# More expert weight blocks loaded ahead, and the last expert pair returned to its tokens by a matrix product

### What is the reference?

```python
def hierarchical_moe(h, w_rg, b_rg, w_re, b_re, w_gate, w_up, w_down):
    ...
    e_w, e_idx = lax.top_k(jax.nn.softmax(e_sel, axis=-1), TOP_K)
    e_w = e_w / jnp.sum(e_w, axis=-1, keepdims=True)
    weights = (g_w * e_w).astype(h.dtype)
    expert = (g_idx * EXPERTS_PER_GROUP + e_idx).reshape(-1)
    order = jnp.argsort(expert)
    inv = jnp.argsort(order)
    xs = tok[order // TOP_K]
    sizes = jnp.bincount(expert, length=N_EXPERTS).astype(jnp.int32)
    hg = lax.ragged_dot(xs, w_gate, sizes)
    hu = lax.ragged_dot(xs, w_up, sizes)
    ys = lax.ragged_dot(jax.nn.silu(hg) * hu, w_down, sizes)
    ys = ys[inv].reshape(N, TOP_K, D)
    out = jnp.einsum('nkd,nk->nd', ys, weights)
    return out.reshape(B, T, D)
...
    y = hierarchical_moe(h, ...)
    x = x + ga2 * rmsnorm(y, ln2_post[l])
```

### What was edited?

- Three buffers are added. Two (`we`) lie over constants and small tensors that only the first part and the attention use, and hold blocks 13 and 14, then take part in the rotation, which is now of 14; one lies in `wo1`, over `xlo`, holds block 12 once and then belongs to the overflow weights again. Fifteen blocks are issued before one waits for a use.
- The overflow phases run in pairs 3 to 14 instead of 4 to 15.
- The last pair's rows are not scattered. Its column of `spread` is filled with zeros before the first pair; a matrix `last_rows`, whose entry for a row and a token is the token's weight or 0, is built early, and four products of it with `Yb` give the last pair's part of each token, which is added to the sum of the rows read back. The read-back starts once the other 19 outputs are scattered.
- The residual is turned (`Xtok`) and the gain broadcast (`gain`) during the last pair instead of after it, and the gates' weights are computed in pair 1.

```diff
--- before.py
+++ after.py
@@ -48,12 +48,29 @@
 CAP = 64
 OVER = 8
 NPAIR = NEXP // 2
-WBUF = 12
+WBUF = 14
+ONCE = 12
+
+
+def expert_buffer(i):
+    if i <= ONCE:
+        return i if i < ONCE else WBUF
+    return i - 1 if i <= WBUF else (i - WBUF - 1) % WBUF
+
+
+def last_in_buffer(i):
+    if i <= WBUF:
+        return None
+    return i - WBUF - 1 if i - WBUF - 1 < ONCE else i - WBUF
+
+
 SLOTS = 2 * T2
 GLA_BANK = [0, 1, 4, 5]
 GLA_U = [(4, 0, 0), (4, 256, 0), (5, 0, 1), (4, 0, 2), (5, 256, 1)]
 SCORE_AT = [0, META, 2 * META + P]
 HG_BANK = [5, 7]
+RESID_BANK = [(0, 3), (6, 7)]
+LAST_BANK = [(1, 2), (0, 3)]
 SORT_BANK = [0, 1, 2, 3, 4, 5, 7, 6]
 HEADS = [0, 4, 1, 5, 2, 6, 3, 7]
 CW = 256
@@ -125,7 +142,7 @@
 
 PAIRS = [(e, e + 1) for e in range(0, NEXP, 2)]
 OVERS = [(e, e + 1) for e in range(NEXP, NEXP + OVER, 2)]
-PHASE_FROM = 4
+PHASE_FROM = 3
 PHASES = [(q, kind) for q in range(len(OVERS)) for kind in ("ga", "gb", "dn")]
 
...
@@ -222,26 +239,31 @@
         mix_end = top[0]
         sq_at = top[0]
         sq = sb("sq", [P, 4, T])
+        rs_at = top[0]
         rs = sb("rs", [P, 2, T])
-        ident, ones_1 = sb("ident", [P, P]), sb("ones_1", [P, P])
-
-        ones_d, ones_v, ones_a, ones_f = (sb(n, [P, P]) for n in ("ones_d", "ones_v", "ones_a", "ones_f"))
+        ident, ones_1, ones_d = (sb(n, [P, P]) for n in ("ident", "ones_1", "ones_d"))
+        same_at = top[0]
+        same_c = sb("same_c", [P, P])
+        iota = sb("iota", [P, SLOTS])
+        iota32 = sb("iota32", [P, NEXP])
...
         restart = sb("restart", [P, T2])
         onesrow = sb("onesrow", [40, T])
         sel = sb("sel", [72, FOX_H], F32R)
-        slope_at = top[0]
         slope_i = sb("slope_i", [P, ATT_H, P], BF16)
         dist = sb("dist", [P, 2 * P], BF16)
-        iota32 = sb("iota32", [P, NEXP])
         PC = sb("PC", [P, RBLK * P])
         wsm = sb("wsm", [P, DEPTH, KT, 40])
         wa1 = sb("wa1", [17, DEPTH, 256])
         bfo = sb("bfo", [40, DEPTH])
+        glr1 = sb("glr1", [17, T])
...
@@ -340,7 +360,12 @@
         wo.append(over_tile("wo1", (xlo_at, 4 * KT * T), [P, 8 * CW]))
         xsl = over_tile("xsl", (xhi_at, 4 * KT * T), [P, 2, 2, KT, CAP])
         Yb = over_tile("Yb", (XN_at, 4 * KT * T), [P, 2, D])
-        iota = over_tile("iota", (slope_at, 2 * ATT_H * P), [P, SLOTS])
+        last_rows = over_tile("last_rows", (rs_at, 8 * T), [P, SLOTS])
+        Xtok = over_tile("Xtok", (xlo_at, 4 * KT * T), [P, 2, D])
+        gain = over_tile("gain", (wo0_at, 4 * 8 * CW), [P, D])
+        junk = over_tile("junk", (sq_at, 16 * T), [P, D])
+        we = [over_tile(f"we{i}", (early_at + 4 * 8 * CW * i, 4 * 8 * CW), [P, 8, CW]) for i in range(2)]
+        assert early_at + 2 * 4 * 8 * CW <= early_end
         tri = over_tile("tri", (same_at, 4 * P), [P, P])
 
...
@@ -620,20 +646,22 @@
         flat = lambda t: t[:, :, :].rearrange("p a b -> p (a b)")
         one_, two_ = SLOT[EXPERTS_AT - 2], SLOT[EXPERTS_AT - 1]
         ebuf = [flat(raw[(EXPERTS_AT + u) % RAW]) for u in range(RAW)] + [flat(t) for t in wx + wy] + \
-               [flat(t) for s_ in (one_, two_) for t in (over_whi[s_], over_wlo[s_])]
-        ebuf_sem = [s_raw[(EXPERTS_AT + u) % RAW] for u in range(RAW)] + s_wx + [s_x, s_prm]
-        ebuf_base = [total[(EXPERTS_AT + u) % RAW] for u in range(RAW)] + [0] * 6 + [48, PRM_ALL]
+               [flat(t) for s_ in (one_, two_) for t in (over_whi[s_], over_wlo[s_])] + \
+               [flat(t) for t in we] + [wo[1][:, :]]
+        ebuf_sem = [s_raw[(EXPERTS_AT + u) % RAW] for u in range(RAW)] + s_wx + [s_x, s_prm] + s_we
+        ebuf_base = [total[(EXPERTS_AT + u) % RAW] for u in range(RAW)] + [0] * 6 + [48, PRM_ALL] + [0] * 3
         elanded, filled = {}, list(ebuf_base)
         for n in range(EXPERTS_AT, len(CHUNKS)):
-            u = (n - EXPERTS_AT) % WBUF
+            u = expert_buffer(n - EXPERTS_AT)
             filled[u] += 16
             elanded[n] = filled[u]
 
         def buffer_free(eng, n):
 
-            u = (n - EXPERTS_AT) % WBUF
-            if n - WBUF >= EXPERTS_AT:
-                eng.wait_ge(s_w_used.sem, s_w_used.after(CHUNKS[n - WBUF]))
+            u = expert_buffer(n - EXPERTS_AT)
+            was = last_in_buffer(n - EXPERTS_AT)
+            if was is not None:
+                eng.wait_ge(s_w_used.sem, s_w_used.after(CHUNKS[EXPERTS_AT + was]))
             elif u < RAW:
                 eng.wait_ge(s_w_lo.sem, s_w_lo.after(CHUNKS[n - RAW]))
             elif u < RAW + 2:
@@ -642,10 +670,12 @@
                 eng.wait_ge(s_mixed2.sem, s_mixed2.after(3))
             else:
                 eng.wait_ge(s_w_used.sem, s_w_used.after(CHUNKS[EXPERTS_AT - (2 if u < RAW + 6 else 1)]))
+                if u in (WBUF - 2, WBUF - 1):
+                    eng.wait_ge(s_mixed2.sem, s_mixed2.after(7))
 
         def expert_landed(pe, n):
 
-            pe.wait_ge(ebuf_sem[(n - EXPERTS_AT) % WBUF], elanded[n])
+            pe.wait_ge(ebuf_sem[expert_buffer(n - EXPERTS_AT)], elanded[n])
 
 
 
@@ -876,9 +906,9 @@
             for n in range(EXPERTS_AT, len(CHUNKS)):
                 buffer_free(sp, n)
                 kind, _, e = CHUNKS[n][0]
-                u = (n - EXPERTS_AT) % WBUF
+                u = expert_buffer(n - EXPERTS_AT)
                 sp.dma_start(ebuf[u], expert_rows(kind)[P * e:P * e + P, :]).then_inc(ebuf_sem[u], 16)
-            sp.wait_ge(s_scat[0], 16 * ((len(Y_ORDER) + 1) // 2))
+            sp.wait_ge(s_scat[0], 16 * (len(Y_ORDER) // 2))
             sp.wait_ge(s_scat[1], 16 * (len(Y_ORDER) // 2))
             for t in range(2):
@@ -990,6 +1020,7 @@
 
                 if f == 0:
                     pool.wait_ge(s_over.sem, s_over.after())
+                    pool.wait_ge(s_w_used.sem, s_w_used.after(CHUNKS[EXPERTS_AT + ONCE]))
                 else:
                     q_, kind_ = PHASES[f - 1]
                     pool.wait_ge(s_w_used.sem, s_w_used.after((kind_, 0, OVERS[q_][1]), 0))
@@ -1009,7 +1040,11 @@
                                         oob_is_err=False).then_inc(s_scat[y % 2], 16)
 
             pool.wait_ge(s_dest.sem, s_dest.after(0))
-            for p in range(NPAIR + 1):
+            fill(Yb[:, 1, :], 0.0)
+            pool.indirect_dma_start(out=spread[:, :], out_offset=bass.IndirectOffsetOnAxis(ap=dest[:, NPAIR - 1:NPAIR], axis=0),
+                                    in_=Yb[:, 1, :], in_offset=None, bounds_check=SLOTS - 1,
+                                    oob_is_err=False).then_inc(s_scat[1], 16)
+            for p in range(NPAIR):
                 if p >= 1:
                     return_rows(PAIRS[p - 1])
                 f, q, kind = phase_at(p)
@@ -1380,9 +1415,12 @@
             def y_left(ab):
 
                 y = Y_ORDER.index(ab)
-                act.wait_ge(s_w_used.sem, s_w_used.after(("dn", 0, ab[1]), 0))
-                if y >= 2:
-                    act.wait_ge(s_scat[y % 2], 16 * (y // 2))
+                if ab == PAIRS[-1]:
+                    act.wait_ge(s_resid.sem, s_resid.after("half"))
+                else:
+                    act.wait_ge(s_w_used.sem, s_w_used.after(("dn", 0, ab[1]), 0))
+                if y:
+                    act.wait_ge(s_scat[y % 2], 16 * (y // 2 + y % 2))
                 act.activation(Yb[:, y % 2, 0:512], ps[4 + 2 * (y % 2)][:, :], ACT.Copy).then_inc(s_y_left.sem, s_y_left.event(y))
 
             take_a(0)
@@ -1399,8 +1437,16 @@
                     if q >= 1:
                         act.wait_ge(s_w_used.sem, s_w_used.after(("dn", 0, OVERS[q - 1][1]), 0))
                     act.activation(hut_o[:, :, :].rearrange("p j n -> p (j n)"), ps[3][:, 0:256], ACT.Copy).then_inc(s_hut_copied.sem, s_hut_copied.event("over", q))
+                if p == NPAIR:
+                    act.wait_ge(s_gain.sem, s_gain.after(0))
+                    act.activation(gain[:, 0:512], ps[0][:, :], ACT.Copy).then_inc(s_tail_act.sem, s_tail_act.event("gain"))
+                    act.preload_act_table_set("natural_log_exp_and_others")
                 if p >= 1:
                     y_left(PAIRS[p - 1])
+                if p == NPAIR - 1:
+                    for t in range(2):
+                        act.wait_ge(s_resid.sem, s_resid.after(t, 0))
+                        act.activation(Xtok[:, t, 0:512], ps[RESID_BANK[t][0]][:, :], ACT.Copy).then_inc(s_tail_act.sem, s_tail_act.event("resid", t))
                 if p < NPAIR:
                     act.wait_ge(s_w_used.sem, s_w_used.after(("gb", 0, PAIRS[p][1]), 0))
                     if p >= 1:
@@ -1417,13 +1463,15 @@
                     y_left(OVERS[q])
                 if phase_at(p + 1)[2] == "ga":
                     take_over_a(phase_at(p + 1)[1])
-            act.preload_act_table_set("natural_log_exp_and_others")
             for t in range(2):
                 act.wait_ge(s_yl[t], 32)
                 act.wait_ge(s_tail_dve.sem, s_tail_dve.after("gates"))
```

(126 more changed lines are left out.)

### What does the profiler show before the change?

How to read it: one execution, slowest core, us unless ns; L and a number is a source line. 1 busy time by engine, 2 the same in 40 slices (tenths; PEclk the granted TensorE clock), 3 DMA queues, 4 the chain that set the end, 5 groups by cost and what they waited for, 6 DMA issues and landing times.

```text
span 1235.0 us, 20589 instructions
## 1 busy us (share of the span) xinstructions
PE 1149.7 (93%) x8444; PEld 971.9 (79%) x8444; DVE 663.8 (54%) x1217; ACT 524.8 (42%) x916; POOL 103.0 (8%) x165
## 2 busy tenths in 40 slices
PE   6999999999999999989999999799987789989993
PEld 4888888999999887879999999778886545545551
DVE  4555557888744655457789754666455431111103
ACT  5444445555643444444565644464553221111112
POOL 5000000000000000000040000000000011212210
PEclk9999989999999899989999999899997899999997
DMA  9444346777546345245776556334335399999982
GB/s 292 128 166 154 128 127 203 208 222 212 173 166 191 115 135 170 85 154 171 213 225 177 182 172 193 103 103 116 90 129 247 117 387 418 417 418 417 416 333 108
DMA packets 199513, 252.67 MB, mean 205 GB/s; under 512 B 19808, under 2 KB 179084, under 8 KB 187132
## 3 DMA queue, kind: packets, MB, share of 16 engines
q1 hardware_dynamic: 185312, 223.55, 53.1%
q0 software_dynamic: 13744, 27.67, 6.5%
q10 hardware_dynamic: 363, 0.14, 0.0%
HBM read 273.34 MB, written 11.53 MB: 231 GB/s over the span
## 4 chain that ended last, share of the span: by engine, by line
PE 73%; DMA 11%; DVE 7%; ACT 4%; issue 3%; SPq 1%; DVEq 0%; ACTq 0%; POOLq 0%
PE ps L775 17%; PE ps L776 16%; PE ps L777 16%; DMA wy<-in_w_exp_gate 9%; PE ps L2512 4%; PE ps L2525 3%; PE ps L717 2%; ACT whi L747 2%; PE ps L2115 2%; DMA raw<-in_w_exp_gate 1%; DVE wlo L756 1%; PE ps L2182 1%; PE ps L2116 1%; PE ps L2504 1%; PE ps L2153 1%
## 5 line engine op out<-in xcount | busy, mean ns | idle before, releaser
L775 PE MATMUL ps<-xhi,whi 128*128 128x272 f32 (+2 forms) x1424 | 430.1, 302 | 19.7 <-DVE xlo L771 10.9
L776 PE MATMUL ps<-xlo,whi 128*128 128x272 f32 (+2 forms) x1424 | 414.0, 291 | 0.0
L777 PE MATMUL ps<-xhi,wlo 128*128 128x272 f32 (+2 forms) x1424 | 412.4, 290 | 0.0
L756 DVE TENSOR_TENSOR wlo<-raw,whi 128x2048 fp32r<-128x2048 f32 (+1 forms) x115 | 259.4, 2255 | 159.6 <-ACT whi L747 159.5
L775 PEld LDWEIGHTS ps<-xhi,whi 128*128 128x128 f32 x1424 | 275.2, 193 | 34.2 <-issue 25.0
L747 ACT ACTIVATE whi<-raw 128x2048 fp32r<-128x2048 f32 (+1 forms) x115 | 216.2, 1881 | 149.8 <-PE ps L777 149.7
L776 PEld LDWEIGHTS ps<-xlo,whi 128*128 128x128 f32 x1424 | 275.2, 193 | 0.9 <-issue 0.5
L777 PEld LDWEIGHTS ps<-xhi,wlo 128*128 128x128 f32 x1424 | 274.7, 193 | 0.0
L775 PE MATMUL ps<-hhi,whi 128*128 128x272 f32 (+1 forms) x352 | 100.7, 286 | 0.7 <-DVE wlo L756 0.6
L776 PE MATMUL ps<-hlo,whi 128*128 128x272 f32 (+1 forms) x352 | 100.2, 285 | 0.0
L777 PE MATMUL ps<-hhi,wlo 128*128 128x272 f32 (+1 forms) x352 | 99.9, 284 | 0.0
(11 more groups left out here) (420 smaller groups left out, 1569.9 us busy)
## 6 DMA issues: line engine op xcount, KB each, us to landing
raw<-in_w_up SPq DMA_DIRECT2D x88, 512.0 KB
raw<-in_w_in SPq DMA_DIRECT2D x33, 1024.0 KB
ada<-in_w_ada POOLq DMA_DIRECT2D x48, 512.0 KB, 5.1
raw<-in_w_exp_gate SPq DMA_DIRECT2D x16, 1024.0 KB
raw<-in_w_exp_up SPq DMA_DIRECT2D x16, 1024.0 KB
wx<-in_w_exp_down SPq DMA_DIRECT2D x16, 1024.0 KB
wy<-in_w_exp_gate SPq DMA_DIRECT2D x16, 1024.0 KB
raw<-in_w_down SPq DMA_DIRECT2D x16, 896.0 KB
```

The lines of the kernel that those rows point to most:

```text
L756: dve.tensor_tensor(wlo[SLOT[n]][:, 0:nk, :], raw[n % RAW][:, 0:nk, :], whi[SLOT[n]][:, 0:nk, :].bitcast(F32), ALU.subtract).then_inc(s_w_ ...
L775: pe.matmul(dst, ah, bh, start=first, stop=False, **kw)
L776: pe.matmul(dst, ah, bl, start=False, stop=False, **kw)
L777: return pe.matmul(dst, al, bh, start=False, stop=last, **kw)
```

### How long did it take before?

| | us |
|---|---|
| median of 3 runs (lowest to highest) | 1236.36 (1234.91 to 1242.99) |
| the profiled execution, its own time | 1236.75 |
| its span in the trace | 1235.0 |

### What did the forecast say?

The prediction took the weight stream to bound the kernel behind the first pair. Its terms, 7.3 - 0.7 + 8.3 = 15 us (1.2%), gave 1221.3 us, range 1216.5 to 1227.

### Did it help?

Change in run time: -1.1%.

| | before | changed kernel |
|---|---|---|
| median, us | 1236.59 | 1224.61 |
| lowest to highest | 1234.91 to 1242.99 | 1221.61 to 1225.82 |
| ratio, 95% interval | | 0.9886 (0.9865 to 0.9908) |
| profiled execution, its own time and span | 1236.75, 1235.0 | 1224.10, 1222.4 |

The kernel is 12.0 us faster by the medians of four executions each, 1.1% by the ratio. The same table of windows as the earlier trace rows, now for the changed kernel: between 945 and 955 us, where the DMA engines moved 2 GB/s before, they now move most of the three blocks (245 GB/s), and between 1180 and 1190 the stream is already running out.

A forecast was written before the change was run, and what follows sets the result against it.

The forecast's parts named there:

- The weight stream was the limit before: Behind the first pair: DMA engines never pause (418 GB/s), TensorE idles 4.05 of 40 us, last gate product waits for weights.
- Three blocks of 1.05 MB ahead let each later block land 7.5 us earlier: Weight stream: three more blocks fit into the DMA pause from 955 to 965 us, so later blocks land 7.5 us earlier.
- TensorE has enough slack to follow, so 7.3 us arrive: From 1000 to 1180 us TensorE idles 12.3 us, enough for a 3.5 us overflow phase more; last gate product near 1185.
- The last pair: an overflow phase out, transposes and gain in, 0.7 us longer: Last gate product to end of last down product: -3.6, +2.0 and +1.95 us, with waits 20.2 instead of 19.5.
- Behind the last down product 14 to 16 us instead of 23.3: After the last down product: the read-back runs beside the last pair, leaving 14 to 16 us, 8 less.
- The sum: Whole kernel: 7.3 - 0.7 + 8.3 = 15 us faster, 1.2%.
- The stream's term: Up to the last gate product: 7.3 us gained from the three blocks loaded ahead.
- the end's: Behind the last down product: 8.3 us gained in the sum.
- The full form: Once phases begin one pair earlier TensorE sets the pace, blocks buy nothing, read-back is held: 1238 us; no chance of its own.
- The milder form: Partial form of that rival: 3 us of the 7 lost, 1224 us; called more likely, no chance of its own.

### Why the total came out right and one of its terms did not

The prediction put the changed kernel at 1221.3 us (1216.5 to 1227); it measured 1224.6. The main cause of the gain is the new end: the last pair's rows no longer go through a scatter and a read-back behind the last down product but are added by four matrix products, and from the last pair's gate product to the end of the program it takes 32.5 us instead of 42.8. The three blocks loaded early, together with the overflow phases moved one pair ahead, gave only 1.8 us in the trace. The blocks alone gave 6.8 us; in the changed kernel the overflow weights' round trip became the limit.

- **The weight stream was the limit before.** Right. In the kernel before, TensorE waited 11.9 us for the weight stream between 1005 and 1192 us and 0.4 us for overflow weights, and with the overflow phases taken off their loads that kernel did not change (ratio 0.9999, 0.9974 to 1.0023).
- **Three blocks of 1.05 MB ahead let each later block land 7.5 us earlier.** Nearly right, as a statement on the stream. The blocks alone in the kernel before shortened the way from the first pair's gate product to the last pair's from 218.5 to 211.7 us, 6.8 us, and the kernel to 0.9942 (0.9924 to 0.9961).
- **TensorE has enough slack to follow, so 7.3 us arrive.** This is the step that failed. It counted TensorE's idle time (12.3 us) against the extra overflow phase (3.5 us) and put the wait for the overflow weights at nothing. In the changed kernel that way took 216.7 us, 1.8 less than before. An overflow phase can start only when its weights have landed, and they can be issued only when the phase before has ended. In the trace one such round is 0.8 us to GpSimd's first issue, 1.3 us to its second, 9 to 10 us to the landing, 3.65 us for the phase. From the first phase at 1018.35 to the twelfth at 1186.24 it is 11 rounds of 15.26 us on average: eight ended in a wait of TensorE for the load, and in three the load was there in time and TensorE's own work took 14.5 to 14.9 us. The last gate product stands right behind the twelfth phase, at 1189.90. Before, the twelfth phase stood behind the last gate product (1203.43), and the waits for the stream covered the rounds. With the phases reading a tile on chip instead, so that only TensorE's wait for those landings was gone, the way fell to 211.8 and 211.5 us in two traces. The time fell to 1219.33 us beside 1224.12 for the changed kernel; an earlier timing of the same kernel, 1219.72 to 1227.03, had not told the two apart. So with the blocks in place, the phases one pair earlier took back 5 of the 7 us (216.7 against 211.7).
- **The last pair: an overflow phase out, transposes and gain in, 0.7 us longer.** Missed by a little: from the last gate product to the end of the last down product it was 19.3 us after 19.5, 0.2 shorter. The pieces were as read (3.6 out, 1.90 and 1.98 in); the waits around the last transposes were shorter than assumed. The phase that left paid back most of what its move cost ahead of it: 5 us there against 3.6 here, so about 1.4 us net by these lengths, an estimate. No run had the blocks and the new end with the phases left where they were.
- **Behind the last down product 14 to 16 us instead of 23.3.** Right in kind, too careful in size: it took 13.2 us (1209.22 to 1222.4). The terms, laid end to end, come to more than the stated 14 to 16 (products 3.5, eight passes 4.8, squares and root 2, four last passes 2.4, store 3: 15.7 us before the copy and its delay). What the sum had on the path and the trace has beside it are the squares and the root: ScalarE did them from 1213.64 to 1216.95, while VectorE ran its adds and gain passes from 1212.32 to 1217.20. The left half of the copy, too, came before the last down product had ended (1207.55), so that the first product with `last_rows` followed at once. The read-back landed for its first half before the last down product ended, so ScalarE scaled it at 1208.04, and VectorE's first sum started at 1209.21 and delayed the right-hand copy to 1210.42, as foreseen. The passes took 0.68 to 0.74 us instead of 0.6, but with hardly a gap. The timeline of VectorE in the changed kernel, then two lines of ScalarE's:

```profile
1209.21 1.28 DVE L2064 SCALAR_TENSOR_TENSOR yl<-yl,rt 128x1024 f32<-128x1024 f32 x1 [3.63 <-ACT yl L1469]
1210.42 0.68 DVE L2059 COPY Yb<-ps 128x512 f32<-128x512 f32 x1
...
1212.32 2.48 DVE L2139 TENSOR_TENSOR yl<-ps,yl 128x512 f32<-128x512 f32 x4
1214.72 2.48 DVE L2144 TENSOR_TENSOR yl<-yl,gain 128x512 f32<-128x512 f32 x4
1217.12 2.73 DVE L2151 SCALAR_TENSOR_TENSOR yl<-yl,ss,Xtok 128x512 f32<-128x512 f32 x4
```
```profile
1213.64 1.06 ACT L1474 ACTIVATE junk<-yl 128x1024 f32<-128x1024 f32 x1 [2.55 <-DVE yl L2139]
...
1216.75 0.20 ACT L1478 ACTIVATE ss<-ss 128x1 f32<-128x1 f32 x1
```

- **The sum.** Forecast 7.3 - 0.7 + 8.3 = 15 us. Read from the two spans it is 2.3 (the last gate product, 0.5 of it from the first product's earlier start) + 0.2 + 10.1 = 12.6. The stream's term was 5 us too high, the last pair's 0.9 and the end's 1.8 too low. That the total still fell inside the range is in part luck: the second and third misses made up for half of the first.
- **The rivals of the prediction.** The full form, that TensorE and not the stream sets the pace, the blocks buy nothing and the kernel takes 1238 us, did not come about: without its waits for the overflow loads TensorE covered the way in 211.5 us, and the read-back was not held. The milder form, 3 of the 7 us lost and 1224 us in all, named the right term and the right total, but the loss was 5 us, and what held TensorE was mostly a transfer, in eight rounds of eleven, and not its own work.

What stays open: no run showed whether the landing of an overflow load can be made shorter, or whether an earlier first load (issued at 1006.43, behind a scatter, and landed 11.78 us later) would move all the rounds ahead; and the tail was not taken apart into read-back, gain and residual.

### What carries over to other kernels?

Idle time of an engine is slack only if the work meant to fill it is ready then. Before moving a step that loads its operands into a single buffer, write down its round (end of use, issue, landing, use) and compare it with the pace that the stage is to reach: here 15.26 us a round hid behind a stage of 15.65 us a pair (31.31 us for the last two pairs ahead of the last gate product in the kernel before) and showed as soon as the stage was to be faster and a round more had to fit in front of the same mark. Two gains on one path are not additive until such a second limit is ruled out, and running each part alone is the quickest way to see it.

### What was not expected of the hardware?

An overflow load that moves next to nothing still took 9 us to land. While one pair of them and a scatter were in flight in the changed kernel, the GpSimd queue (q0) moved 0.01 MB in 435 packets between 1100 and 1111 us, and the second load of the pair landed 9.00 us after its issue, while the weight stream (q1) held the engines. The views are the DMA queues of that window and the chain of the changed kernel:

```profile
q1 hardware_dynamic: 628, 4.59, 99.6%
q0 software_dynamic: 435, 0.01, 2.3%
```
```profile
1101.40 9.00 DMA wo<-in_w_exp_gate,wrow
```

A scatter of an output shows the same two sides: 8.2 us to landing beside the stream in the changed kernel (DMA issues between 1176 and 1187 us), 2.63 us with empty engines at the end of the kernel before (and 2.6 us for the changed kernel's last scatter, at 1198.97, when the stream had run out).

```profile
spread<-Yb,dest POOLq DMA_INDIRECT x1, 8.2
```
```profile
1213.29 2.63 DMA spread<-Yb,dest
```

The Trainium skill, page "DMA: Bandwidth & Descriptors", section "Anatomy of one DMA — SWDGE (gpsimd) path", gives about 2.0 us fixed plus the bytes at 436 GB/s for a DMA issued by GpSimd. For the scatter with empty engines, which moved 0.19 MB, that makes 2.4 us, an estimate from that page, and the trace is near it (2.63 us); for 0.01 MB beside the stream it would be 2.0 us, an estimate from the same figures, and the trace shows 9 to 10, so here the measurement decides. The same page of the Trainium skill, section "Queues, rings and completion order", says that each DMA engine takes its queue rows in turn, one packet at a time; that many small packets of one queue then wait for the stream's packets at every turn would fit these rows, but no run here isolates it.

The time to the first pair's gate product, a stretch whose computation no edit touches, was 972.2 to 974.7 us in seven traces and 980.7 in one, whose mean granted clock of TensorE was 0.952 over the span where the others had 0.960 to 0.968. Differences of 4 us between these kernels were therefore read from lengths inside the traces.
